# A hybrid RG-LRU / attention / mixture-of-experts layer: another form of the recurrence gate, weight differences on GpSimd, and two reordered waits

## What was changed

- The recurrence gate: ScalarE no longer computes `a` with Exp. From th = tanh(4 r softplus(-lam)), which it had computed already, VectorE now makes 1 + th, its reciprocal w, a = 2w - 1, and 2 sqrt(th) w as the factor of the input. The square root moves behind the Gelu, and the copies of blocks 14 and 15 come ahead of both.
- Five passes over weights, the three first differences and the last one of pair 1, and the last one of pair 0, move from VectorE to GpSimd; the three first ones of pair 2 stay on VectorE and move ahead of the sum of squares. The additions of pair 0 are no longer split around them.
- The Sin of the rotary angles moves, on ScalarE, ahead of the copies that empty the first product's PSUM banks (`qkv_ready`).
- `AWAKE` goes from 4 to 2, and the second tile's rank goes to another bank, its first matmul behind the wait.

```diff
@@ -82,7 +82,7 @@
 LOADS = EXPERT_CHUNKS // 2
 AHEAD = 8
 AHEAD_PAIRS = 3
-AWAKE = 4
+AWAKE = 2
 PLE_STEP = {3: 0, 4: 1, 5: 2}
 USED = (3, 4, 7, 8, 10, 12)
 PAIRS = RING // 2
@@ -608,10 +608,24 @@
             for c in range(13, 2 * CB):
                 scale_block(c)
 
+            pool.wait_ge(chunks_used, WIN_CHUNKS)
+            w_arrived(pool, 1)
+            b11, b12, b22 = w_block(1, 0, 0), w_block(1, 0, 1), w_block(1, 1, 1)
+            pool.tensor_tensor(w_sums[1][:, 0, :], b22, b12, ALU.subtract).then_inc(made_pool, 1)
+            pool.wait_ge(made_pool, 1)
+            pool.tensor_tensor(b12, b12, b11, ALU.subtract).then_inc(made_pool, 1)
+            pool.wait_ge(made_pool, 2)
+            first_b21 = w_last(pool, 0)
+            pool.wait_ge(made_dve, MADE_IN + 3)
+            pool.tensor_tensor(first_b21, first_b21, w_sums[0][:, 1, :], ALU.subtract).then_inc(made_pool, 1)
+            pool.tensor_tensor(w_sums[1][:, 1, :], b22, b12, ALU.subtract).then_inc(made_pool, 1)
             pool.wait_ge(lru_act, 4)
             for c in range(CB):
                 pool.tensor_scalar(gt[:, c, :], gt[:, c, :], prmT[:, 64 + c:65 + c], None, ALU.mult
                                    ).then_inc(made_pool, 1)
+            b21 = w_last(pool, 1)
+            pool.wait_ge(made_pool, 4)
+            pool.tensor_tensor(b21, b21, w_sums[1][:, 1, :], ALU.subtract).then_inc(made_pool, 1)
             pool.wait_ge(msBA_ready, 2)
             pool.tensor_tensor(rstd[:, 4:6], ss[:, 4:6], expo[:, 0:2], ALU.pow).then_inc(rBA_ready, 1)
 
@@ -690,6 +704,10 @@
             act.wait_ge(lam_sum, 2)
             act.activation(sp[:, 3, :], sp[:, 2, :], ACT.Ln).then_inc(lam_act, 1)
 
+            act.wait_ge(lam_sum, 4)
+            act.activation(trig[:, :, :, :], angles[:, 0:2, :, :], ACT.Sin).then_inc(lam_act, 1)
+
+
             act.wait_ge(rstd_ready, 1)
             act.wait_ge(prm_ps, 3)
             act.activation(r_row, ps[:, 0, 0:T], ACT.Copy).then_inc(r_row_ready, 1)
@@ -698,8 +716,6 @@
                 ins = act.activation(qk[:, t, 0:8, :], ps[:, 2 + t, :].rearrange("p (h d) -> p h d", h=8), ACT.Copy,
                                      scale=rstd[:, t:t + 1])
             ins.then_inc(qkv_ready, 1)
-            act.wait_ge(lam_sum, 4)
-            act.activation(trig[:, :, :, :], angles[:, 0:2, :, :], ACT.Sin).then_inc(lam_act, 1)
             act.wait_ge(zeroed, 1)
             act.wait_ge(pieces_added, STEPS)
             act.wait_ge(qkv_ready, 1)
@@ -796,22 +812,18 @@
                                ).then_inc(gates_ready, 1)
             act.wait_ge(gates_ready, CB)
             act.wait_ge(lam_sum, 3)
-            act.wait_ge(xc_ready, 2)
-            for c in range(CB):
-                ins = act.activation(xl_flat[:, c, :], t1[:, c, :], ACT.Exp, scale=sp[:, 1, c:c + 1])
-            ins.then_inc(lru_act, 1)
-            act.wait_ge(lru_act, 1)
             for c in range(CB):
                 ins = act.activation(t1[:, c, :], t1[:, c, :], ACT.Tanh, scale=sp[:, 5, c:c + 1])
-            step(ins)
-            act.activation(t1[:, :, :], t1[:, :, :], ACT.Sqrt).then_inc(lru_act, 1)
+            ins.then_inc(lru_act, 1)
             copy_block(14)
             copy_block(15)
 
             act.wait_ge(in_scaled, 2 * CB)
             act.activation(gt[:, :, :], gt[:, :, :], ACT.Gelu_apprx_tanh).then_inc(lru_act, 1)
-
             act.wait_ge(lru_dve, 1)
+            act.activation(t1[:, :, :], t1[:, :, :], ACT.Sqrt).then_inc(lru_act, 1)
+
+            act.wait_ge(lru_dve, 2)
             act.activation(t1[:, :, :], gt[:, :, :], ACT.Square).then_inc(lru_act, 1)
 
             act.wait_ge(msBA_ready, 2)
@@ -1020,7 +1032,6 @@
             step(dve.tensor_tensor(sp[:, 3, :], sp[:, 3, :], sp[:, 1, :], ALU.mult))
             step(dve.tensor_tensor(sp[:, 5, :], sp[:, 3, :], sp[:, 4, :], ALU.add))
 
-            step(dve.tensor_scalar(sp[:, 1, :], sp[:, 5, :], -8.0, None, ALU.mult))
             dve.tensor_scalar(sp[:, 5, :], sp[:, 5, :], 4.0, None, ALU.mult).then_inc(lam_sum, 1)
 
             dve.wait_ge(prm_ps, 3)
@@ -1214,37 +1225,38 @@
 
 
             dve.wait_ge(gates_ready, CB)
-            step(dve.tensor_tensor(t2, t2, xc, ALU.mult))
+            dve.tensor_tensor(t2, t2, xc, ALU.mult)
+            dve.wait_ge(lru_act, 1)
+            step(dve.tensor_scalar(xl_flat, t1, 1.0, None, ALU.add))
+            dve.reciprocal(xl_flat, xl_flat).then_inc(lru_dve, 1)
+            dve.wait_ge(lru_dve, 1)
+            dve.tensor_scalar(xc, xl_flat, 2.0, -1.0, ALU.mult, ALU.add)
+            dve.wait_ge(lru_act, 3)
+            step(dve.scalar_tensor_tensor(out=xl_flat, in0=t1, scalar=2.0, in1=xl_flat, op0=ALU.mult, op1=ALU.mult))
+            step(dve.tensor_tensor(t2, t2, xl_flat, ALU.mult))
+            for c in range(CB):
+                ins = dve.tensor_tensor_scan(xl_flat[:, c, :], xc[:, c, :], t2[:, c, :], 0.0, ALU.mult, ALU.add)
+            step(ins)
             dve.wait_ge(lru_act, 2)
-            step(dve.scalar_tensor_tensor(out=t1, in0=xl_flat, scalar=1.0, in1=t1, op0=ALU.add, op1=ALU.mult))
-            step(dve.tensor_tensor(t2, t2, t1, ALU.mult))
-            for c in range(CB):
-                ins = dve.tensor_tensor_scan(xc[:, c, :], xl_flat[:, c, :], t2[:, c, :], 0.0, ALU.mult, ALU.add)
-            step(ins)
-            dve.wait_ge(lru_act, 3)
-            dve.tensor_tensor(gt, gt, xc, ALU.mult).then_inc(lru_dve, 1)
-
-            w_difference(0, 3, 8)
+            dve.tensor_tensor(gt, gt, xl_flat, ALU.mult).then_inc(lru_dve, 1)
+
             dve.wait_ge(rBA_ready, 1)
-            add_products(0, 0, 5)
-            dve.wait_ge(chunks_used, WIN_CHUNKS)
-            for which in range(3):
-                w_difference(1, which, 9 + which)
-            add_products(0, 5, STEPS)
+            add_products(0, 0, STEPS)
+            w_difference(2, 0, 8)
+            w_difference(2, 1, 9)
+            w_difference(2, 2, 10)
             dve.wait_ge(lru_act, 4)
             dve.tensor_reduce(ysum, t1.rearrange("p c t -> p t c"), AX, ALU.add).then_inc(made_dve, 1)
-            add_products(1, 0, 5)
-            w_difference(1, 3, 13)
-            for which in range(3):
-                w_difference(2, which, 14 + which)
+            add_products(1, 0, 12)
             dve.wait_ge(ssA_ps, 1)
             dve.tensor_scalar(ss[:, 4:6], ps[:, 0, 0:NT], 1.0 / D_LRU, EPS, ALU.mult, ALU.add).then_inc(msBA_ready, 1)
-            dve.wait_ge(made_pool, CB)
-            y_differences(2, 16)
-            add_products(1, 5, STEPS)
+            add_products(1, 12, 13)
+            dve.wait_ge(made_pool, 4 + CB)
+            y_differences(2, 11)
+            add_products(1, 13, STEPS)
             dve.wait_ge(rBA_ready, 2)
             add_products(2, 0, 5)
-            w_difference(2, 3, 21)
+            w_difference(2, 3, 16)
             add_products(2, 5, STEPS)
 
             def add_A(t, n):
@@ -1311,7 +1323,7 @@
 
                 dve.wait_ge(chosen_ready, t + 1)
                 dve.wait_ge(rank_ps, t + 1)
-                step(dve.scalar_tensor_tensor(out=rankm[:, t, 0:NE], in0=ps[:, 5 - t, NE * t:NE * t + NE], scalar=1.0,
+                step(dve.scalar_tensor_tensor(out=rankm[:, t, 0:NE], in0=ps[:, 5, NE * t:NE * t + NE], scalar=1.0,
                                               in1=route[:, 7, t, :], op0=ALU.add, op1=ALU.mult))
 
             dve.wait_ge(route_consts, 3)
@@ -1751,24 +1763,34 @@
 
                 product(j, 0, y_block(j, 0, 0), arrived(j, 0, 0), 4 * (j > 0))
                 product(j, 1, y_block(j, 0, 1), arrived(j, 1, 0))
-                pe_.wait_ge(made_dve, MADE_IN + (7, 11, 20)[j])
+                if j == 0:
+                    pe_.wait_ge(made_dve, MADE_IN + 7)
+                elif j == 1:
+                    pe_.wait_ge(made_pool, 4)
+                else:
+                    pe_.wait_ge(made_dve, MADE_IN + 15)
                 product(j, 2, y_sums[:, 1, :, :], w_sums[j][:, 1, :])
                 product(j, 3, y_sums[:, 0, :, :], arrived(j, 0, 1))
                 product(j, 4, y_sums[:, 2, :, :], w_sums[j][:, 0, :])
                 if j == 1:
-                    pe_.wait_ge(made_dve, MADE_IN + 12)
+                    pe_.wait_ge(made_dve, MADE_IN + 11)
                     pe_.wait_ge(pieces_added, STEPS * 2)
                     for t in range(NT):
                         ins = mm(ps[:, 0, t:t + 1], ysum[:, P * t:P * t + P], ones_c[:, 0:1], start=True, stop=True)
                     ins.then_inc(ssA_ps, 1)
                 product(j, 5, y_sums[:, 3, :, :], arrived(j, 1, 1))
-                pe_.wait_ge(made_dve, MADE_IN + (8, 13, 21)[j])
+                if j == 0:
+                    pe_.wait_ge(made_pool, 3)
+                elif j == 1:
+                    pe_.wait_ge(made_pool, 5 + CB)
+                else:
+                    pe_.wait_ge(made_dve, MADE_IN + 16)
                 product(j, 6, y_block(j, 1, 1), arrived(j, 1, 0))
 
             pair(0)
             pair(1)
```

(6 more changed lines are left out.)

## What the kernel has to compute

```python
xn = rmsnorm(x, g_mix)
x_lru, gate_lru, q, k, v = split(xn @ w_in)              # 1024, 1024, 1024, 256, 256
xc = causal_conv(x_lru, conv_w, conv_b)                  # 4 taps
# RG-LRU
r = sigmoid(xc @ w_a + b_a); i = sigmoid(xc @ w_i + b_i) # block-diagonal weights
log_a = -8 * r * softplus(-lam)
a = exp(log_a)
u = sqrt(-expm1(2 * log_a)) * (i * xc)
s[t] = a[t] * s[t-1] + u[t]                              # scan over the tokens
yA = s * gelu(gate_lru)
yB = attention(rope(rmsnorm(q)), rope(rmsnorm(k)), v)    # banded, with sinks
h = x + concat(rmsnorm(yA), rmsnorm(yB)) @ w_out
h = h + moe(rmsnorm(h))      # 4 groups of 8 experts, top group, top 2 experts in it
h = h + sigmoid(rmsnorm(h) @ w_pg + b_pg) * rmsnorm(p @ w_ple)
```

## Where the time went without the edit

| | before |
|---|---|
| time, median of 3 runs | 1352.51 us (1351.92 to 1357.16) |
| profiled execution | 1351.92 us, span 1350.1 us |
| TensorE (PE) busy | 1069.8 us, 79% of the span |
| VectorE (DVE) busy | 357.1 us, 26% |
| ScalarE (ACT) busy | 160.2 us, 12% |
| GpSimd (POOL) busy | 65.9 us, 5% |
| DMA | 476.15 MB, mean 353 GB/s |
| chain that ended last | DMA 50%, PE 46% |

### Profiler output for the unedited kernel

How to read it: one execution, slowest core, us unless ns; L and a number is a source line. 1 busy time by engine, 2 the same in 40 slices (tenths; PEclk the granted TensorE clock), 3 DMA queues, 4 the chain that set the end, 5 groups by cost and what they waited for, 6 DMA issues and landing times.

```text
span 1350.1 us, 13890 instructions
## 1 busy us (share of the span) xinstructions
PE 1069.8 (79%) x5984; PEld 495.6 (37%) x5984; DVE 357.1 (26%) x513; ACT 160.2 (12%) x318; POOL 65.9 (5%) x66
## 2 busy tenths in 40 slices
PE   8999999999975876766566676767565656899998
PEld 4468887446432322222222222323232212233333
DVE  1843736963421121212112120000000000111116
ACT  1112316003210110000000000000000000000012
POOL 0112112300000020000000000000000000000000
PEclk9999999999998998888888888877787887999999
DMA  9737333366999999999999999999999999999991
GB/s 352 229 115 259 125 125 125 124 250 256 415 400 429 428 431 431 428 426 428 430 428 432 429 421 428 415 429 426 413 428 414 427 428 410 383 396 389 395 347 62
DMA packets 89326, 476.15 MB, mean 353 GB/s; under 512 B 10080, under 2 KB 10224, under 8 KB 67760
## 3 DMA queue, kind: packets, MB, share of 16 engines
q1 hardware_dynamic: 83168, 471.88, 86.0%
q0 software_dynamic: 560, 2.88, 0.6%
q10 hardware_dynamic: 5536, 0.47, 0.3%
HBM read 473.12 MB, written 2.10 MB: 352 GB/s over the span
## 4 chain that ended last, share of the span: by engine, by line
DMA 50%; PE 46%; SPq 2%; issue 1%; DVE 1%; ACT 0%; DVEq 0%
DMA ring<-in_w 50%; PE ps L1619 8%; PE ps L1901 6%; PE ps L1740 5%; PE ps L2078 5%; PE ps L1981 5%; PE ps L1586 4%; PE ps L1563 2%; PE ps L1779 2%; PE ps L2036 2%; PE ps L1867 2%; SPq L534 1%; PE ps L1860 1%; PE ps L2049 1%; SPq L453 1%
## 5 line engine op out<-in xcount | busy, mean ns | idle before, releaser
L1981 PE MATMUL ps<-ring,area 128*32 128x512 f32 x1024 | 166.3, 804 | 121.5 <-DMA ring<-in_w 121.5
L1901 PE MATMUL ps<-ring,area 128*32 128x512 f32 x976 | 147.7, 725 | 112.2 <-DMA ring<-in_w 112.2
L1352 DVE TENSOR_TENSOR h<-ps,h 128x2048 f32<-128x2048 f32 x32 | 73.3, 2292 | 286.8 <-PE ps L1867 286.8
L1981 PEld LDWEIGHTS ps<-ring,area 128*32 128x32 f32 x1024 | 43.2, 139 | 231.4 <-issue 231.4
L1619 PE MATMUL ps<-hT,ring 128*128 128x256 f32 x512 | 112.9, 380 | 0.0
L1901 PEld LDWEIGHTS ps<-ring,area 128*32 128x32 f32 x976 | 31.5, 122 | 209.7 <-issue 209.3
L1619 PEld LDWEIGHTS ps<-hT,ring 128*128 128x128 f32 x512 | 96.5, 190 | 14.0 <-issue 1.2
L1407 DVE TENSOR_TENSOR hT<-area,ps 128x128 f32<-128x128 f32 x16 | 4.6, 288 | 317.4 <-ACT area L939 317.4
L2078 PE MATMUL ps<-ring,area 128*128 128x512 f32 x176 | 79.9, 596 | 4.5 <-ACT area L950 3.0
L1860 PE MATMUL ps<-area,hs 128*128 128x128 f32 x512 | 64.3, 279 | 0.6 <-DVE area L1333 0.6
L2036 PE MATMUL ps<-ring,hT 128*32 128x512 f32 x472 | 57.3, 613 | 8.1 <-DMA ring<-in_w 5.3
(11 more groups left out here) (325 smaller groups left out, 992.3 us busy)
## 6 DMA issues: line engine op xcount, KB each, us to landing
ring<-in_w SPq DMA_DIRECT2D x126, 2048.0 KB, 20.6
ring<-in_w SPq DMA_DIRECT2D x63, 1024.0 KB, 14.6
ring<-in_w SPq DMA_DIRECT2D x14, 4096.0 KB, 25.3
ring<-in_w_in SPq DMA_DIRECT2D x28, 1024.0 KB, 14.2
ring<-in_w_out SPq DMA_DIRECT2D x16, 1024.0 KB, 8.0
ring<-in_w_pg SPq DMA_DIRECT2D x11, 1024.0 KB, 14.2
area<-in_w SPq DMA_DIRECT2D x2, 2048.0 KB, 14.8
hs<-in_w SPq DMA_DIRECT2D x4, 1024.0 KB, 14.5
```

The source lines that it names most:

```text
L1352: dve.tensor_tensor(h[:, t, :], ps[:, bank:bank + 4, :].rearrange("p b n -> p (b n)"), h[:, t, :], ALU.add).then_inc(acc_done, 1)
L1901: ins = mm(ps[SLOTS * g:SLOTS * g + SLOTS, 0, :], XG[:, b, k, SLOTS * e:SLOTS * e + SLOTS], s[:, D_EXP * kk:D_EXP * kk + D_EXP], start=(k ...
L1981: ins = mm(ps[SLOTS * g:SLOTS * g + SLOTS, 0, :], XG[:, b, k, SLOTS * e:SLOTS * e + SLOTS], s[:, D_EXP * kk:D_EXP * kk + D_EXP], start=(k ...
```

## Forecast, written ahead of the run

TensorE was taken to bound the front part and the DMA the rest from about 335 us; 1352.5 + 1.9 (Sin) + 7 (GpSimd and VectorE taking turns) = 1361.4 us, predicted as 1361, range 1353 to 1371.

## Timing with the edit

Run time went up by 1.4%.

The kernel after the change takes 1373.04 us (median of 5 runs, 1372.50 to 1374.42) against 1352.51 us before; the ratio is 1.0141, 95% interval 1.0119 to 1.0162. The kernel before ran between 1351.92 and 1357.16 us, so the medians differ by 20.5 us and the ratio, over all executions, comes to about 19 us. That is slower, and lies above the predicted range.

The account below looks back on a forecast made before the run.

Parts of the forecast that it names:

- What bounds the kernel: TensorE without a gap from 41 to 334 us, full DMA from about 335; a front stall moves the end by its length.
- The Sin ahead of the copies: Input product 4 waits for copies now behind the Sin, so it starts about 1.9 us later.
- The two engines take turns: Weight differences: a GpSimd 128x256 one of about 0.6 us took 1.79 beside VectorE's pass, so the two alternate.
- The size of that stall: Pair 0's last difference, or the additions and sum of squares, come late by 4 to 12 us; 7 taken.
- Two matmuls fewer at the router gain nothing: At the router, the rank's weight load still waited 0.82 us for VectorE behind all four matmuls, so no gain.
- The other side: Engines share better, reciprocal fits the Gelu wait, no product waits: only 1.9 us remain, 1354.4 us; within 0.5% given 0.36.

## Looking back

### Why the prediction was wrong

**The main cause.** The kernel became slower by 1.41%, about 19 us, because five passes over 128x2048 moved to GpSimd, where each takes 4.5 us or more, and where each shuts VectorE's passes with two SBUF inputs out until it is over. In the changed kernel two VectorE passes took 5.93 and 6.50 us in place of 2.29 and 2.70, and the scan 8.96 in place of 5.17, so TensorE, which had run without a gap, waited 6.48 us for the additions that empty its PSUM banks and 4.27 us for the sum of squares. Moving the five differences alone (and VectorE's additions into their new order), with gate, Sin and router as before, cost 0.81%, about 11 us (1366.32 us against 1354.27); with the five passes cut to 64 columns, and all else as in the changed kernel, TensorE's work from the first output product to the experts took 116.16 us, where it takes 132.55 us in the changed kernel and 115.79 us before.

**What bounds the kernel: right.** The prediction said that TensorE bounds the front part and the DMA the rest, so that a stall in front comes out at the end in full length. It does: in the profiled executions TensorE was later by 22.6 us behind the router, waits and slower matmuls together with 1.35 us from the untouched beginning, and the span is longer by 22.4 us, with 476.15 MB moved in both.

**The Sin ahead of the copies: right.** Product 4 of the input was said to start about 1.9 us later; its wait is 1.31 us. Sin and copies together took 1.66 us, since they overlap a little, and the Sin started 0.4 us ahead of product 4's turn. No run moved the Sin alone; the wait is there, 1.29 to 1.31 us, in the four kernels that have the move and in none of the four others.

**The two engines take turns: right in kind.** The prediction read from one row of the kernel before, a short GpSimd instruction that took 1.79 us in place of about 0.6 and ended just behind a VectorE pass, that the two engines take turns. That is what the runs show. The Trainium skill, "SBUF — State Buffer", section "SBUF: two separate sides", says the same: the shared pair of ports is "an exclusive lock, not a bandwidth split", held for the whole instruction. The trace agrees: VectorE's delayed passes each end 2.1 us after a GpSimd pass, close to the 2.29 us that such a pass takes alone. So does the kernel whose GpSimd passes were split into eight pieces: VectorE's two passes went back to 2.48 and 2.70 us, and the kernel took 1365.67 us in place of 1373.04.

**The size of that stall: the step that failed.** The prediction put 4 to 12 us on GpSimd's differences and took 7; TensorE's work from the first output product to the experts grew by 16.76 us. Three things in that term were wrong:

- It said that *either* the last difference of pair 0 *or* the additions and the sum of squares come late, and priced one wait. GpSimd's difference was in time, but the additions and the sum of squares both made TensorE wait, one after the other: 6.48 + 4.27 = 10.75 us. A further collision, 6.48 us for 2.29 in a VectorE difference of pair 2, stood between them.
- It left out what follows a wait. TensorE's clock was 1.00 up to the idle stretch and 0.56 in the 7 us behind it, so eight matmuls took 6.46 us and not 3.60; with the four small ones (1.01 for 0.50) and sixteen in 9.19 us for 7.11, that is 2.86 + 0.51 + 2.08 = 5.45 us. With the waits it makes 16.2 of the 16.76 us; of the rest 0.2 us lie at the router.
- It named the reciprocal and gave it no duration. It takes 12.95 us over 128x2048, where adding 1 takes 1.22, and the Sqrt could start only at its end. With the gate alone changed the kernel took 1.0040 of the time before, with its VectorE passes at 2.29 us, so this is a cost of its own, about 5 us there, where VectorE still made all the differences. On top of the moved differences it is smaller: that same part of TensorE's work takes 129.76 us with the differences moved alone and 132.55 us with all of the change.

**Two matmuls fewer at the router gain nothing: nothing was gained, but the term of zero may be too low.** The weight load for the rank waited 2.76 us for VectorE in place of 0.82, TensorE stood still for 1.94 of them, the clock fell again, and the 32 matmuls that gather the tokens for the experts took 6.76 us in place of 3.81. The prediction counted on the DMA being full from about 335 us on; its share fell to 0.76 right behind these matmuls, since no slot came free. With the router part put back the kernel took 1371.04 us, 2.0 us less than 1373.04, but the intervals of the two ratios overlap (1.0102 to 1.0138, and 1.0119 to 1.0162), so that a cost is likely and not shown. With the router part alone changed it took 1354.99 against 1354.27 us, no difference: there the same wait was not followed by a low clock. Why the clock stayed up in one kernel and fell in the other stays open. Earlier waits aren't needed for it: with GpSimd's passes cut to 64 columns TensorE ran without a gap up to the router, and the same 32 matmuls took 6.49 us.

**The other side.** That the engines share better than that, so that no product waits, did not come about in any run: wherever a long GpSimd pass met a VectorE pass with two SBUF inputs, the one that came second waited for the other's end.

**What the sum would have been.** With both waits and the slow matmuls behind them, 1352.5 + 1.9 + 16.2 = 1370.6 us; the 2.95 us at the gather bring it to 1373.5, against 1373.04 measured. So the stall alone, rightly sized, still ends just inside the stated range of 1353 to 1371 us, and the 2.95 us carry it out. That the sum agrees within 0.5 us is luck in part: its terms come from one profiled execution of each kernel, it keeps the predicted 1.9 us where 1.31 were measured, and the executions of the kernel before alone differ by 5 us.

### What to carry to other kernels

Before work is moved to GpSimd, don't ask only whether its engine has time, but which VectorE instructions run meanwhile: each with two SBUF inputs that came second waited here for the end of the GpSimd instruction beside it, so its price is the length of that instruction, and a row of short VectorE instructions pays it again and again (22.28 us for a scan of 5.17). If such work must be on GpSimd, short pieces do less harm to VectorE, at GpSimd's own expense (11.79 us for a difference that took 5.37 in one piece). And where TensorE has no gap, price a new wait with the slow matmuls behind it, and add up all the waits of a late chain, not the largest.

### What the runs showed of the hardware that was not expected

- Not every VectorE instruction is shut out. The reciprocal (one input) took 12.95 us both beside a GpSimd pass of 4.53 us and without one, and 13 additions with one of their two inputs in PSUM took 8.64 us, 0.66 us each, beside the split GpSimd passes; two of them with GpSimd idle took 1.41 us. But one input is no free pass: multiplying by 2 and subtracting 1 over 128x2048 took VectorE 1.23 us with GpSimd idle and 1.69 us beside the split passes.
- The reciprocal took 6.3 ns per column (12.95 us / 2048), and adding a constant 0.6 (1.22 us / 2048). The Trainium skill, "VectorE: DVE Perf Modes", section "First, the fixed hardware budget", describes it as an iterative divide with a repeat count of 8. An estimate from that, taken as eight cycles per column at the 0.96 GHz of the same page, is 17.1 us; the measured 12.95 us decides.
- Whether TensorE's clock falls behind a wait of 1.94 us differs between kernels with the same instructions at that place: 0.56 in the 7 us behind it with the whole change, 1.00 with the router part alone. And it can fall with no wait at all ahead of it: in the kernel with the router part alone it was 0.88 from 322 to 326 us and 0.69 from 326 to 330, with TensorE busy all the time, and sixteen matmuls took 8.30 us in place of 7.03. No run here says why.
